# A decoder layer on eight cores: five tiles projected under the load of w_in, gates first, sample state in a stage of its own, 28 transfers in flight

## The chip, the cores and the metric

The kernel runs on the 8 cores of one Trainium2 chip. Each core works on its own data (one prompt of 2048 tokens and 16 of the 128 sample sequences) with the same program, and the cores don't talk to each other. The metric is the device time of the slowest core, in microseconds (us); lower is better.

## The reference, cut to what matters

One layer of a hybrid decoder for a prompt group and a sample group:

```python
a = rmsnorm(h, norm_mix)
u, vg, q, k, vm, o, zi, zf = split(a @ w_in)        # 6 x 512 columns and 2 x 4 gate columns
y_gm = gelu(u) * (W_s @ layernorm(gelu(vg)) + b)    # gMLP: causal 128x128 mixing, 4 heads
hm, state = mlstm(q, k, vm, zi + b_i, log_sigmoid(zf + b_f), state)   # chunk after chunk
y_ml = sigmoid(o) * rmsnorm(hm)                     # 4 heads of 128
h = h + concat(y_gm, y_ml) @ w_out
h = h + square(relu(rmsnorm(h) @ w_up)) @ w_down    # 1024 -> 4096 -> 1024
h = h + sigmoid(rmsnorm(h) @ w_ple_gate) * (p @ w_ple_proj)
y = rmsnorm(h)                                      # also returned: new mLSTM states, v rows
```

The mLSTM state (C, n, m) goes from chunk to chunk of the prompt; the sample group (8 tokens a sequence) starts from states given in DRAM.

## The kernel before, in words

A core has 17 tiles of 128 tokens: 16 of the prompt in order, and as tile 7 the sample tile. **Phase one** runs over the tiles: N (norm, transpose), P (projection by w_in, six pieces of 512 columns and the 8 gate columns, each evacuated by ACT or DVE), G (gate rows: log sigmoid, running sum and maximum, exponentials, the weight matrix BIG1), P1 (transposes of q and k, and the gMLP part up to its half of YT), M1 (mLSTM products and the running state CST), M2 (normalise, the other half of YT, output projection by w_out, residual sum in H1, store to hscr), B (norm for the MLP). Groups of three tiles then go through the up stage in 8 chunks (`stage_up`: product with a piece of w_up, relu on ACT, square on DVE and POOL in turn, store to gscr). **Phase two** loads gscr and hscr tile by tile: w_down (`stage_down`), the embedding gate and the final norm (`stage_C`), and the update of the sample states.

All weights come as float32 and are cast to bf16 by DMAs on POOL's queue. w_in is loaded at once, w_out later; w_up comes in pieces of 1 MB through a ring of three buffers, and is kept in DRAM as bf16 (`wub`) for the later groups; w_down and the gate weights are cast into DRAM (`wdb`, `wgb`, `wpb`) in phase one and loaded as the buffers of phase one come free. Other DMAs go through SP's queue.

The order of work is made by a planner, the class `Sched`. Every operation is recorded with its cost, its reads and writes, and a priority: the time of its event in the list `events`. The planner plays the program through: among the operations that are ready on an engine by its reckoning, it takes that with the lowest priority. So the planned times in `base` are priorities and not promises; each engine then executes its list strictly in order, waiting on semaphores. A DMA's landing is reckoned from its bytes (`DMA_RATE`, 330 GB/s). Each queue has `NDMASEM` semaphores that its DMAs use in turn; a DMA waits for the one that had its semaphore before, so for the twelfth DMA back (lines 13 and 361).

What the first tiles need shares memory with later work: `NE = 3` early copies of AT, U, VN, QTOK (in the w_up ring), KTOK, VAUG, SGM, YT and BIG1 (in the buffers of the up stage). In phase two the pieces of w_down (WD) lie over buffers of phase one; the last of WD[1]'s three that are loaded together lies over CST, which the stores `o_Cp` read. WP and the first buffer G lie over H1, which the stores to hscr read.

## Time and profile before

| | before |
|---|---|
| median of 3 runs | 1106.66 us (1098.47 to 1107.08) |
| the profiled execution | 1094.92 us |
| its span on the slowest core | 1093.3 us (other cores 1081.5 to 1092.5) |
| PE / VectorE / ACT / POOL busy | 951.5 / 494.5 / 448.2 / 335.2 us |
| mean granted clock of TensorE | 0.930 |
| moved by DMA | 167.88 MB |

The profile is one execution on its slowest core, in us from its first instruction. PE is TensorE, DVE VectorE, ACT ScalarE; SP issues most DMAs. An engine's busy time does not tell whether it runs at full clock: the granted clock of TensorE stands beside it, as a share of 2.4 GHz. Since one helper records each kind of operation, its line says little (L194 is every matmul group of `mm`, L374 every DMA); what is written and read, and when, says more. Behind an instruction stands how long its engine sat idle before it, and what ended the wait.

### The profile page before, as it was taken

The numbers are of one execution on the slowest core, as the hardware profiler recorded it, in microseconds if no ns is written. First come the engines' busy times: TensorE is split into PE (matmuls) and PEld (weight loads), VectorE is DVE, ScalarE is ACT, GpSimd is POOL, SyncE is SP. The second block draws the span as 40 slices with busy tenths as digits, with TensorE's granted clock in tenths as the row PEclk, the third lists the DMA queues.
The fourth block names the chain that finished last, engine by engine and source line by source line (L and its number), as shares of the span: only waits on it lengthen the run. The fifth ranks groups of instructions, "written<-read, shape, count | busy, mean of one in ns | idle before, by whom it ended". The sixth has DMA issues, their size and how long they took to land.

```text
span 1093.3 us, 17929 instructions; the slowest of 8 cores (1081.5 to 1093.3 us)
## 1 busy us (share of the span) xinstructions
PE 951.5 (87%) x5710; PEld 517.2 (47%) x5710; DVE 494.5 (45%) x1045; ACT 448.2 (41%) x956; POOL 335.2 (31%) x559
## 2 busy tenths in 40 slices
PE   2688679998796999979999999269999999999994
PEld 1244344554463555545555555146444444444441
DVE  1343545553552566646565655002254344443433
ACT  3235545663563665646465653112233222222322
POOL 5311223543423434424444343112112112121211
PEclk9897669999898999989999999589999999999997
DMA  9980175999597967786696378973344445353310
GB/s 169 155 124 1 40 170 145 183 204 267 149 153 114 205 173 184 178 210 157 175 180 188 128 235 209 213 252 110 120 150 160 148 128 169 104 182 112 128 33 38
DMA packets 96992, 167.88 MB, mean 154 GB/s; under 512 B 15984, under 2 KB 76656, under 8 KB 88452
## 3 DMA queue, kind: packets, MB, share of 16 engines
q1 hardware_dynamic: 58420, 124.68, 36.1%
q0 software_dynamic: 38480, 42.06, 26.8%
q8 instruction: 47, 0.77, 0.3%
q14 instruction: 45, 0.37, 0.1%
HBM read 148.67 MB, written 60.07 MB: 191 GB/s over the span
## 4 chain that ended last, share of the span: by engine, by line
PE 71%; DMA 16%; DVE 4%; issue 3%; ACT 2%; POOL 2%; SPq 0%; DVEq 0%; POOLq 0%; ACTq 0%
PE pb L194 63%; PE pb L220 5%; PE pb L217 4%; DMA gscr<-AR 3%; DMA AR<-w_in 3%; DMA AR<-snT 2%; DMA wdb<-w_down 2%; DVE AR L513 2%; ACT AR L483 2%; DMA AR<-sC 2%; DVE AR L503 2%; DMA hscr<-AR 1%; POOL AR L503 1%; DMA AR<-gscr 1%; DMA AR<-xp 1%
## 5 line engine op out<-in xcount | busy, mean ns | idle before, releaser
L194 PE MATMUL pb<-AR 128*128 128x512 bf16 (+4 forms) x4316 | 847.3, 354 | 82.6 <-ACT AR L483 37.4
L194 PEld LDWEIGHTS pb<-AR 128*128 128x128 bf16 x4316 | 407.9, 100 | 462.9 <-issue 125.6
L483 ACT ACTIVATE AR<-pb 128x384 f32<-128x384 f32 (+4 forms) x379 | 193.9, 522 | 405.8 <-PE pb L194 231.3
L503 POOL TENSOR_TENSOR AR<-AR 128x1 f32<-128x1 f32 (+6 forms) x265 | 234.6, 890 | 235.1 <-ACT AR L483 122.7
L483 ACT ACTIVATE AR<-AR 128x1024 bf16<-128x1024 f32 (+2 forms) x255 | 170.8, 682 | 144.7 <-DVE AR L503 48.4
L503 DVE TENSOR_TENSOR AR<-AR 128x384 bf16<-128x384 f32 (+9 forms) x225 | 112.1, 510 | 147.7 <-ACT AR L483 105.5
L509 POOL TENSOR_SCALAR AR<-AR 128x1 f32<-128x1 f32 (+1 forms) x102 | 24.6, 241 | 287.5 <-ACT AR L483 223.3
L513 DVE SCALAR_TENSOR_TENSOR AR<-AR,pb 128x129 f32<-128x129 f32 (+1 forms) x162 | 60.5, 413 | 115.0 <-ACT AR L483 98.0
L217 PE MATMUL pb<-AR 128*128 128x128 bf16 (+2 forms) x824 | 74.3, 229 | 40.0 <-ACT AR L483 27.0
L513 DVE SCALAR_TENSOR_TENSOR AR<-AR 128x128 bf16<-128x128 f32 (+3 forms) x153 | 94.0, 636 | 33.5 <-POOL AR L503 23.6
L503 DVE TENSOR_TENSOR AR<-pb,AR 128x1024 bf16<-128x1024 bf16 (+1 forms) x68 | 73.5, 1086 | 51.1 <-PE pb L217 39.2
L220 PE MATMUL pb<-AR 128*128 128x129 bf16 (+3 forms) x570 | 83.6, 260 | 10.4 <-DVE AR L520 2.6
L217 PEld LDWEIGHTS pb<-AR 128*128 128x128 bf16 (+2 forms) x824 | 59.6, 105 | 64.5 <-issue 49.7
L503 DVE TENSOR_TENSOR AR<-AR,pb 128x512 f32<-128x512 f32 x68 | 46.7, 687 | 80.4 <-PE pb L194 79.2
L220 PEld LDWEIGHTS pb<-AR 128*128 128x128 bf16 (+1 forms) x570 | 59.4, 131 | 39.4 <-issue 18.0
L483 ACT ACTIVATE AR<-pb,AR 128x128 f32<-128x128 f32 (+2 forms) x153 | 45.1, 370 | 73.7 <-DVE AR L520 40.3
L520 DVE COPY AR<-pb 128x258 f32<-128x258 f32 (+4 forms) x87 | 26.1, 317 | 50.5 <-PE pb L220 50.1
L483 ACT ACT_TABLE_LOAD x33 | 42.3, 1283 | 15.2 <-DMA AR<-xp 5.8
L374 POOL DMA_DIRECT2D AR<-pp x16 | 10.0, 627 | 83.7 <-PE pb L217 69.1
L520 POOL CAST AR<-AR 128x512 bf16<-128x512 f32 (+1 forms) x33 | 22.7, 693 | 31.6 <-PE pb L220 15.6
L513 DVE SCALAR_TENSOR_TENSOR AR<-pb,AR 128x128 bf16<-128x128 f32 (+1 forms) x85 | 25.3, 339 | 15.1 <-PE pb L220 14.1
L509 DVE TENSOR_SCALAR AR<-AR 128x512 f32<-128x512 f32 (+2 forms) x51 | 17.5, 343 | 21.1 <-POOL AR L503 10.4
(27 smaller groups left out, 137.4 us busy)
## 6 DMA issues: line engine op xcount, KB each, us to landing
AR<-wub SPq DMA_DIRECT2D x32, 1024.0 KB, 11.5
gscr<-AR SPq DMA_DIRECT2D x136, 128.0 KB, 8.1
AR<-gscr SPq DMA_DIRECT2D x17, 1024.0 KB, 5.2
hscr<-AR SPq DMA_DIRECT2D x17, 512.0 KB, 9.5
AR<-hscr SPq DMA_DIRECT2D x17, 512.0 KB, 5.6
AR<-xp SPq DMA_DIRECT2D x16, 512.0 KB, 6.3
AR<-w_up POOLq DMA_DIRECT2D x8, 1024.0 KB, 17.7
wub<-AR SPq DMA_DIRECT2D x8, 1024.0 KB, 11.1
```

What stands on the lines that cost most here:

```text
L194: ins = e.matmul(out, l, r, start=(start and i == 0), stop=(stop and i == n - 1))
L217: ins = e.transpose(out, x[1], x[2])
L220: ins = e.matmul(out, l, r, start=(i == 0), stop=(i == len(x) - 1))
L374: lambda e, out=o.a, in_=o.b, sem=sem, kw=o.kw: e.dma_start(out=out, in_=in_, **kw).then_inc(sem, 16))
L483: return S.op("act", lambda e: e.activation(out=out, in_=in_, func=func, **kw), aps(in_, bias, scale), aps(out, accum), cost, TABLES.get(f ...
L503: return S.op(eng, lambda e: e.tensor_tensor(out=out, in0=in0, in1=in1, op=op), [in0, in1], [out], c)
L509: return S.op(eng, lambda e: e.tensor_scalar(out=out, in0=in0, scalar1=s1, scalar2=s2, op0=op0, **kw), aps(in0, s1, s2), [out], vcost(eng, ...
L513: return S.op(eng, lambda e: e.scalar_tensor_tensor(out=out, in0=in0, scalar=scalar, in1=in1, op0=op0, op1=op1), aps(in0, scalar, in1), [o ...
L520: return S.op(eng, lambda e: e.tensor_copy(out=out, in_=in_), [in_], [out], vcost(eng, out, [in_], False, True))
```

## The change

- **Five tiles instead of three** are projected while w_in lands. Tile 3's BIG1, U, VN and QTOK and the x of tiles 4 and 5 (XE) lie over the sample state's buffers, which are free until tile 7; BIG1, U, VN, QTOK of tiles 0 to 2 are in the w_up ring, their AT in the up stage's first operand. From tile 5 on U, VN, QTOK and BIG1 are single, as before from tile 3.
- **w_in's pieces come in another order**: gates, q, k, o, v, vg, u (before: u, vg, o, q, k, v, gates). w_out follows them in the queue at once. Early products may use four PSUM banks instead of two (`bM1E`).
- **P1 is split**: the gMLP part is the stage GM; the output projection is split off M2 as stage O.
- **First loads**: the x tiles are chained, each issued after the one before has landed; constants that are needed later come after the fifth x.
- **Sample state**: its products with the carried state (`stage_SQ`, one head at a time) come before M1; the loads of heads 2 and 3 are issued in them.
- **Transfers**: 28 semaphores for each queue instead of 12; the planner reckons casts at 200 GB/s, loads of the first 60 us at half its rate, and some stores with an added latency (25 us for `o_Cp`, 6 for hscr). In `load_second` the load over CST is last; `o_Np`'s store waits for a later time.

The diff, cut to its core:

```diff
-NDMASEM = 12
+NDMASEM = 28
...
+    CAST_RATE = 200e3
+    ALONE = 60.0
...
-                slow = o.nbytes / self.DMA_RATE
+                cast = _dsize(o.a.dtype) != _dsize(o.b.dtype)
+                slow = o.nbytes / (self.CAST_RATE if cast else self.DMA_RATE)
                 if e == "pool":
                     dma_free = max(dma_free, t + cost) + slow
-                    o.fin = dma_free + 2.0
+                    o.fin = dma_free + 2.0 + o.lat
...
+        XE = X.f32(DM)
+        BIG1 = [R.f32(512, "p (h s) -> p h s", h=4) for _ in range(NE)] + [X.f32(512, "p (h s) -> p h s", h=4), BIG1]
+        U = [R.bf(512) for _ in range(NE)] + [X.bf(512), U]
...
+        PARTS = ((3072, 8), (1024, 512), (1536, 512), (2560, 512), (2048, 512), (512, 512), (0, 512))
...
+        x1_ = S.dma(H1[1], TILES[1]["x"], after=[x0_])
+        S.dma(MTF, cmat[CM_MT:CM_MT + 2].rearrange("k p n -> p k n"), after=[x0_])
+        x2_ = S.dma(H1[2], TILES[2]["x"], after=[x1_])
+        x3_ = S.dma(H1[3], TILES[3]["x"], after=[x2_])
+        x4_ = S.dma(XE, TILES[4]["x"], after=[x3_])
+        S.dma(MLGH, mlg.partition_broadcast(128), after=[x4_])
...
+        S.dma(wt8, wsg.rearrange("k p n -> p k n"), after=[x4_])
+        S.dma(T01, cmat[CM_01:CM_01 + 2].rearrange("k p n -> p k n"), after=[x4_])
+        S.dma(RV, rowv.partition_broadcast(128), after=[x4_])
...
+        S.prio = 9.0
+        load_cast(WOUT, w_out.rearrange("(k p) n -> p k n", p=128))
...
-                        S.dma(o_Cp[h], CST[:, h, 0:128])
+                        S.dma(o_Cp[h], CST[:, h, 0:128], lat=25.0)
...
+        def stage_SQ(t, h):
...
+            if h >= 2:
+                S.dma(CSB[:, :, 0:128], sC[:, h, :, :].rearrange("j d e -> d j e"), eng="pool", lat=4.0)
+            cp("dve", CSB[:, :, 128], NCOL[:, h, :])
...
+            S.mm(pq, [(QTD[:, j, :], CSB[:, j, :]) for j in range(16)])
...
-        base[0] = dict(N=2.0, G=44.0, P1=45.0, M1=52.0, M2=62.0, B=84.0)
...
+        M1E = (46.9, 52.0, 58.0, 80.0, 90.0)
+        M2E = (54.0, 60.0, 67.0, 88.0, 99.0)
+        GME = (66.6, 69.0, 71.5, 87.0, 97.0)
+        OE = (73.0, 75.0, 77.0, 96.0, 106.0)
...
+            base[g] = dict(N=(4.0, 6.0, 8.0, 12.0, 16.0)[g], G=(18.0, 22.0, 27.0, 68.0, 78.0)[g], P1=P1E[g], GM=GME[g], M1=M1E[g],
+                           M2=M2E[g], O=OE[g], B=OE[g] + 0.9)
...
+                events.append(((8.0, 16.0, 26.0, 36.0, 46.0, 56.0, 66.0)[part] + (0.0, 0.4, 0.8, 20.4, 29.0)[g], stage_P,
...
-            T0 = 96.0 + T_TILE * (g - 4)
+            T0 = 100.0 + T_TILE * (g - 5)
...
-            for c in range(3):
+            for c in range(2):
                 load_wd(1, c)
+            S.dma(WG.rearrange("p k n -> p (k n)"), wgb, eng="pool")
             S.dma(WP.rearrange("p k n -> p (k n)"), wpb, eng="pool")
-            S.dma(WG.rearrange("p k n -> p (k n)"), wgb, eng="pool")
+            load_wd(1, 2)
...
-            S.dma(o_Np.rearrange("h d -> d h"), NPC, eng="pool", allow_slow_non_contiguous=True)
+            S.dma(o_Np.rearrange("h d -> d h"), NPC, eng="pool", after=S.last_pe(), allow_slow_non_contiguous=True)
```

## Rows read from the trace of the kernel before

**Rows 1.** The page's 40 slices of 27.3 us: PE's busy tenths.
```profile
PE   2688679998796999979999999269999999999994
```

**Rows 2.** Stretches: length, busy us of PE, PEld, DVE, ACT, POOL; clock, DMA share, GB/s.
```profile
663.00:703.00 40.00, 17.70 (x106) 9.84 (x103) 10.47 (x22) 7.40 (x21) 9.93 (x15) 0.76 0.88 169
...
0.00:80.00 80.00, 45.05 (x237) 20.96 (x237) 23.57 (x42) 23.52 (x37) 27.33 (x107) 0.91 0.97 153
80.00:160.00 80.00, 56.94 (x308) 32.26 (x308) 37.23 (x111) 38.61 (x97) 19.79 (x34) 0.67 0.29 62
160.00:680.00 520.00, 486.10 (x3214) 281.57 (x3213) 284.15 (x641) 285.14 (x647) 210.89 (x293) 0.96 0.79 180
745.00:1093.00 348.00, 332.19 (x1750) 162.06 (x1750) 143.19 (x239) 90.36 (x151) 65.06 (x106) 0.98 0.37 119
```

**Rows 3.** DMA issues of the first 60 us: count, KB each, median us to landing.
```profile
AR<-w_in POOLq DMA_DIRECT2D x1, 1024.0 KB, 58.7
...
AR<-xp SPq DMA_DIRECT2D x4, 512.0 KB, 11.6
...
AR<-w_in POOLq DMA_DIRECT2D x1, 16.0 KB, 57.8
```

**Rows 4.** Timeline, first 50 us: start, us, instruction, count; idle before it and releaser.
```profile
14.32 0.70 SPq L374 DMA_DIRECT2D AR<-mlg  x1
...
19.78 3.57 PE L194 MATMUL pb<-AR 128*128 128x512 bf16 x8 [7.94 <-DMA AR<-w_in]
...
30.17 0.43 DVE L509 TENSOR_SCALAR AR<-AR 128x512 f32<-128x512 f32 x1 [4.63 <-DMA AR<-mlg]
...
43.15 7.07 PE L194 MATMUL pb<-AR 128*128 128x512 bf16 x32
```

**Rows 5.** Timeline of three stalls in phase one, same columns.
```profile
277.30 0.28 DVE L520 CAST AR<-AR 128x16 bf16<-128x16 f32 x2 [13.79 <-DMA AR<-snT]
...
279.42 5.90 PE L194 MATMUL pb<-AR 128*128 128x512 bf16 x16 [10.90 <-DVE AR L503]
...
342.10 8.18 PE L194 MATMUL pb<-AR 128*128 128x129 bf16 x64 [10.08 <-DMA AR<-sC]
...
478.04 0.62 POOL L374 DMA_DIRECT2D AR<-wdb  x1 [12.60 <-DMA wdb<-w_down]
...
482.06 1.01 PE L217 MATMUL pb<-AR 128*128 128x128 bf16 x8 [5.87 <-ACT AR L483]
```

**Rows 6.** Timeline of the passage to phase two, same columns.
```profile
678.34 0.69 DVE L503 TENSOR_TENSOR AR<-AR,pb 128x512 f32<-128x512 f32 x1 [1.04 <-PE pb L194]
...
682.48 20.77 SPq L374 DMA_DIRECT2D gscr<-AR  x6
...
701.43 0.53 POOL L374 DMA_DIRECT2D AR<-wdb  x1 [27.21 <-DMA o_Cp<-AR]
...
703.54 4.61 PE L194 MATMUL pb<-AR 128*128 128x384 bf16 x16 [22.71 <-ACT AR L483]
...
704.09 0.59 SPq L374 DMA_DIRECT2D hscr<-AR  x1
...
718.30 0.62 POOL L374 DMA_DIRECT2D AR<-wpb  x1 [10.25 <-DMA hscr<-AR]
...
720.41 1.87 PE L194 MATMUL pb<-AR 128*128 128x256 bf16 x8 [7.45 <-ACT AR L483]
```

**Rows 7.** SP's waits, 655 to 745 us: us in total, times, longest.
```profile
SPq L343 <- DMA gscr<-AR: 46.1, 9, 13.6
```

**Rows 8.** DMA issues of 655 to 745 us, columns as in rows 3.
```profile
gscr<-AR SPq DMA_DIRECT2D x24, 128.0 KB, 9.7
...
o_Cp<-AR SPq DMA_DIRECT2D x4, 64.0 KB, 26.8
```

**Rows 9.** Stretches of 5 us in the passage, columns as in rows 2.
```profile
680.00:685.00 5.00, 0.83 (x6) 0.29 (x3) 0.00 (x0) 0.27 (x2) 0.00 (x0) 0.84 1.20 286
...
690.00:695.00 5.00, 0.00 (x0) 0.00 (x0) 0.00 (x0) 0.00 (x0) 0.00 (x0) 0.50 0.75 137
```

174 lines of the change are left out of this document (89 added, 85 removed).

## The prediction

> **What bounds the kernel now.** Look first at PE's row in the page's 40 slices of 27.3 us: most are at 9, and there are three holes, the first six slices (0 to 160 us), slice 13 (around 335 us) and slices 26 and 27 (683 to 738 us) [rows 1]. So read time by stretch next [rows 2]. From 160 to 680 us PE is busy 486.1 of 520 us and from 745 us on 332.2 of 348: there only less work would help, and the change takes no matmul away. From 0 to 80 us it is busy 45.05 us at a mean granted clock of 0.91, from 80 to 160 us 56.94 us at 0.67, a mixture of the levels 1.2 GHz (0.5) and 2.4 GHz (1.0). That is about 45.05 x 0.91 + 56.94 x 0.67 = 79 us of work at 2.4 GHz in 160 us; **81 us are lost there**. In the same table the DMA share is 0.97 in the first stretch and 0.29 in the second: the queues are full while w_in lands, and then nearly idle while the gate and memory chains of tiles 0 to 3 run with nothing beside them.
>
> Why so? The transfers say it [rows 3]. The six large pieces of w_in are issued by 7 us; the first lets PE start at 19.78 us [rows 4], the last, issued at about 6.2 us with 58.7 us to landing, is there at about 65 us. The gate columns are 16 KB but are queued last, and land 57.8 us after their issue at 9.3 us, at 67 us. So no tile's gate stage (G) can start before 67 us, and M1, M2 and the output projection of every tile come after G. Only three tiles' projections are there to fill the wait: 32 matmuls of 512 columns take 7.07 us [rows 4], 0.221 us each, so a piece gives three tiles 3 x 8 x 0.221 = 5.3 us of work and the pieces come (65 - 19.8)/5 = 9.0 us apart.
>
> Then the stalls in the middle, by PE's own timeline: 10.90 us behind VectorE, which sat 13.79 us on the load of the sample state's normaliser [rows 5]; 10.08 us for a load of sC; 5.87 us after POOL sat 12.60 us on a w_down cast before it could issue its next load. Together 26.9 us.
>
> Last, the passage from the first phase to the second [rows 6]. POOL stands at the issue of a WD load for 27.21 us because its buffer lies over CST, which o_Cp's store still reads. POOL also squares every second tile of the up stage, ACT's next relu waits for that, and PE waits 22.71 us for ACT. SP in turn issues six gscr stores over 20.77 us, and the residual store of the last tile, whose sum VectorE had finished at 679.0 us, leaves at 704.09 us, behind them. G's first buffer and WP lie where that residual was: both loads wait for this store, POOL with WP's for 10.25 us, and PE waits another 7.45 us. Idle time: 22.71 + 7.45 = 30.2 us. Half of SP's delay is the ring of 12 semaphores: in this stretch it waited 46.1 us, nine times, for gscr stores [rows 7].
>
> **The change, part by part.**
>
> *Start.* Five tiles instead of three are projected under w_in, gates first. A piece then gives 5 x 8 x 0.221 = 8.8 us of PE work per 9.0 us; two tiles' large pieces, 2 x 48 x 0.221 = 21.2 us, move into time in which PE waited. G of tiles 0 to 2 can run from about 15 us on, M1 from v's landing (the fourth large piece, about 20 + 3 x 9.0 = 47 us), instead of from 67. GM is split off P1, so only it waits for the last two pieces. I cost the start by what is still lost. Until the first large piece: 17 us (between 12, if the chained x loads leave w_in more of the queues, and 20 as now). While w_in lands: 4 us (0 to 10). From there until tile 5 and the first up chunk give PE a filler, some 40 us of chains of five tiles: 14 us (5, or at the rate of 80 to 160 us, where 42 us of 80 are lost, 21). At the lower clock: 8 us (3 to 8). Sum 43 us, bounds 20 and 59. The cover is DMA's: w_out follows w_in in the queue and w_up's pieces follow it into the stretch where the share is 0.29, so up chunks are there when PE runs dry; if they are not, the 14 becomes 21. **Start: 81 - 43 = 38 us saved, between 22 and 61.**
>
> *x loads and constants.* They are chained now, each x after the one before, and MLGH, wsg, T01, RV and CS after the fifth. Four x loads in flight together took 11.6 us at the median [rows 3]; one alone should take less, and as half of the SP queue's traffic of that time is moved behind them I estimate half, 5.8 us each: the fifth x is there at 29 us and the constants before 50 us, which the o piece and GM can bear. It costs nothing then; at 11.6 it does (a rival below).
>
> *Sample state.* The products with the state are their own stage, 10 us of plan ahead of M1, and the loads of heads 2 and 3 go with them. PE's wait was 10.08 us and the lead is about that; I take 8 (0 to 10.1), as the landing of a cast varies. The normaliser's load still stands behind two state loads in POOL's queue and its copy still in VectorE's order. What moves is the plan: casts are reckoned at 200 instead of 330 GB/s, two pieces of 1.05 MB are 4 us later in it, so the copy stands later. 4 us of 10.9 (0 to 10.9). The w_down case shifts in the same way, one piece of 2.1 MB by 4 us: 3 of 5.87 (0 to 5.9). **Middle: 15 us, between 0 and 27.**
>
> *Passage.* The load over CST is now the last of its group, and the planner reckons o_Cp's landing 25 us late (26.8 at the median now [rows 8]), so POOL gets it after its other work; o_Np's store of many short packets leaves the stretch. With 28 semaphores SP doesn't wait for the twelfth store back. Then the last residual leaves at about 680 instead of 704 and G's buffer fills some 20 us earlier. What remains: WP's load still waits for that store (10.25 us now), and wdb and wgb bring 9 MB in which every store shares. I leave 8 of 30.2 us: **22 us saved**, between 0 and 30.
>
> Here the trace shows little room in DMA at first: from 680 to 685 us its share is 1.20, with PE busy 0.83 of 5 us [rows 9], and the gscr stores of the passage take 9.7 us at the median [rows 8]. The Trainium skill ("DMA: Bandwidth & Descriptors", section "Queues, rings and completion order") says that each DMA engine takes turns between the queue rows that have work, a packet at a time. By it sixteen more transfers in flight on SP's one row get no larger share, and the passage would stay as long as its bytes: that speaks against this part, and by it the sum would be the first rival's, 1049 us. The trace agrees only in part: from 690 to 695 us the share is 0.75 at 137 GB/s while POOL and SP held issues back; by this row the sum is 1032 us.
>
> *Sum.* 38 + 15 + 22 = 75 us off the profiled execution's 1094.92 (span 1093.3 and 1.6 around it): 1020. The median of the three runs is 1106.66, 11.7 above the profiled one; for a median I add these: **1032 us**.
>
> **Rivals.**
>
> *The passage is bound by bytes.* POOL and SP no longer stand still, but the stores land as late as before. For it: a share of 1.20 as the hole begins [rows 9], 0.88 over it. Against it: that share carries 169 GB/s from 663 to 703 us, less than the 180 of the phase before [rows 2]. It saves 5 instead of 22: 1049 us.
>
> *Late constants.* If a chained x takes 11.6 us, the fifth lands at 5.8 + 4 x 11.6 = 52 us and MLGH, which took from 14.32 to 30.17 us [rows 4], at 68. VectorE takes its work in order, the product with MLGH stands before G and M1 of later tiles, and PE waits for PSUM behind them: the chains start where they do now, only with five tiles projected. Start saves 12: 1058 us. Against it: one transfer in flight, not four.
>
> *The gates do not help.* The chain of five tiles through one RW, one QCS and one CST is as long as the w_in wait, and start saves nothing: 1070 us. For it: PE at a clock of 0.67 from 80 to 160 us, waiting for one engine after another. Against it: that stretch had no projection left to fill it.
>
> *Slower.* The w_up pieces are issued on POOL into buffers that now hold BIG1, U, VN and QTOK of tiles 0 to 2. If an issue stands in front of work that frees its buffer late, POOL is held as at 701 us [rows 6], 22 us of PE each time. It decides from four such blocks: 4 x 22 = 88 us, more than 75 + 11. Against it: the buffers are free once GM of tile 2 is through, which the plan has 8 us before the up stage (71.5 and 79.9), and the planner places an issue by what it waits for.
>
> **How the numbers follow.** Forecast 0.55 (own range 1008 to 1046), bytes 0.14, constants 0.16, no help from the gates 0.06: all of them are faster by over 1% (under 1095.6), about what a measurement of this kernel can tell from no change, 0.91 in sum. Several of the rivals at once and nothing in the middle ends within 1%: 0.05. Blocks on POOL: 0.04. The range reaches from 1003, the forecast with start at its upper bound and a little of the rest, to 1070, and leaves out about 0.15.
>
> **What would show it.** Right: the gates' landing within 20 us of the start; PE busy over 7 of 10 us from 25 to 65 us; M1's first scores before 60 us; the DMA share from 80 to 140 us over 0.7; no POOL wait for o_Cp over 10 us; the last hscr store within 5 us of its sum. Wrong: VectorE or ACT waiting for MLGH, wsg or xp for over 10 us before 60 us (constants); PE idle over 20 us in the passage with POOL free (bytes); POOL held at AR<-w_up (slower). A clock of 0.67 or less over the 80 us after w_in's landing would say that the chains are still alone.

## The result and the profile after

The changed kernel takes **1073.38 us** (median of four runs, 1066.09 to 1100.2), against 1106.84 for the kernel before run beside it: **ratio 0.9707, 95% interval 0.963 to 0.9785**. The one run at 1100.2 is a slow one, in which the cores of one die show a granted clock of 0.90 to 0.92 where the others show 0.94, and the ratio leaves such runs out. The forecast was 1032 us, in a range up to 1070. Profiled execution against profiled execution it is 1094.92 to 1066.09, a gain of 28.8 us where the sum had 75.

The page of the changed kernel, PE's and the DMA engines' busy tenths in 40 slices, here of 26.6 us, and under them stretches (length, busy us of PE, PEld, DVE, ACT, POOL; clock, DMA share, GB/s):

```profile
PE   1769886998999899999999999479999999999993
DMA  9990099989799748795569588862665354443410
...
0.00:80.00 80.00, 42.10 (x258) 23.67 (x259) 18.48 (x47) 28.85 (x61) 14.83 (x97) 0.85 1.00 166
80.00:160.00 80.00, 70.49 (x436) 37.70 (x434) 52.05 (x128) 46.84 (x102) 39.81 (x56) 0.96 0.36 77
160.00:680.00 520.00, 487.22 (x3156) 283.09 (x3156) 262.89 (x623) 281.60 (x634) 202.68 (x288) 0.94 0.80 191
663.00:703.00 40.00, 24.01 (x172) 17.04 (x171) 5.55 (x10) 8.70 (x22) 8.30 (x14) 0.79 0.88 295
```

Beside [rows 1] the hole at slice 13 has closed and the one at the passage is shallower; the start is as ragged as before. Beside [rows 2] the surprise is the first 80 us: five tiles are there to be projected, and PE does less, 42.10 us at a granted clock of 0.85 instead of 45.05 at 0.91. The gain comes in the next 80 us (70.49 at 0.96, where it was 56.94 at 0.67).

**An account by work done.** Stages end at different times in each kernel, so I compare them by work. Over stretches of 5 us, PE's busy time times its granted clock is work (in us at full clock, 2.4 GHz), and the rest of the stretch is lost. All kernels below do the same matmuls (909 to 914 us of work in sum), so a mark of work is about the same place in the program, and the time at which it is reached is the mark plus what was lost until then. Each number is the median of the eight cores of one profiled execution:

```
lost us until work of      79    102    166    514    600    end   passage (514 to 600)
kernel before            77.7   82.5   82.6  123.0  159.6  178.8   37.3
changed kernel           50.4   55.9   69.8   99.9  127.2  146.7   27.5
```

In the changed kernel work 102 is reached at 102 + 55.9 = 158 us, where the start ends; work 514 at 614 us, ahead of the passage; work 600 at 727 us, behind it. So the start had saved 26.6 us by work 102, and **gave 13.8 back by work 166**: 12.8 kept, 38 forecast. The middle (166 to 514) saved 40.4 - 30.1 = 10.3 us, 15 forecast. The passage saved 9.8, 22 forecast. Behind it nothing moved. The cores of one execution scatter (the changed kernel's passage from 26.5 to 31.1), and the middle, which most experiments leave as it is, came out between 19 and 37 in them; so small differences there mean nothing.

**The start**, timeline of the changed kernel (start, us, instruction, count; idle before it and what ended that), and DMA issues in stretches of it (count, KB each, median us to landing):

```profile
25.37 3.40 PE L199 MATMUL pb<-AR 128*128 128x512 bf16 x8 [3.67 <-DVE AR L527]
...
40.31 0.33 SPq L381 DMA_DIRECT2D AR<-mlg  x1
...
49.36 0.43 DVE L516 TENSOR_SCALAR AR<-AR 128x512 f32<-128x512 f32 x1 [9.82 <-DMA AR<-mlg]
...
62.28 0.69 DVE L510 TENSOR_TENSOR AR<-AR 128x512 bf16<-128x512 f32 x1 [11.96 <-DMA AR<-cmat]
...
66.08 3.81 PE L225 MATMUL pb<-AR 128*128 128x128 bf16 x12 [8.26 <-DVE AR L537]
...
131.57 2.73 POOL L381 DMA_DIRECT2D AR<-w_up  x3 [4.96 <-PE pb L222]
...
165.28 4.28 PE L199 MATMUL pb<-AR 128*128 128x384 bf16 x16 [5.46 <-DMA AR<-w_up]
...
AR<-xp SPq DMA_DIRECT2D x5, 512.0 KB, 8.4
...
AR<-w_in POOLq DMA_DIRECT2D x1, 16.0 KB, 5.5
```

The gates land 5.5 us after their issue instead of 57.8 [rows 3]. But the chained x take 8.4 us each at the median, not 5.8: the fifth is there at 40.3 us, where the next transfer, mlg, is issued. VectorE stands 9.82 us for mlg and then 11.96 us for the masks (cmat), until 62.28 us, with the gate chains of tiles 0 to 2 behind it. And w_up's first piece is issued at 131.57 us: after w_out has landed at about 78 us the DMA engines are nearly idle for 50 us (the fourth and fifth slice of the page's row), and PE later waits 5.46 us for w_up.

**The passage**, same columns, and SP's waits from 640 to 740 us (us in total, times, longest):

```profile
657.69 20.00 SPq L381 DMA_DIRECT2D gscr<-AR  x8
661.41 0.69 DVE L510 TENSOR_TENSOR AR<-AR,pb 128x512 f32<-128x512 f32 x1 [1.04 <-PE pb L199]
...
678.31 0.34 SPq L381 DMA_DIRECT2D hscr<-AR  x1
...
686.59 0.63 POOL L381 DMA_DIRECT2D AR<-wpb  x1 [14.72 <-DMA hscr<-AR]
...
688.49 5.28 PE L199 MATMUL pb<-AR 128*128 128x256 bf16 x24 [13.67 <-ACT AR L490]
...
712.23 7.94 PE L199 MATMUL pb<-AR 128*128 128x512 bf16 x31 [7.00 <-DMA AR<-gscr]
...
SPq L350 <- DMA gscr<-AR: 45.7, 16, 11.2
```

POOL's 27.21 us for o_Cp [rows 6] are gone. What was to go with the ring of 12 semaphores has not gone: SP still waits 45.7 us for gscr stores (46.1 in [rows 7]), eight stores still take it 20.00 us, and the residual's store leaves 16 us after its sum is done (662.1 to 678.3). POOL then stands 14.72 us behind it, where it stood 10.25.

### The profile page after: what moved, and what is told of

It reads as the page before. It is cut to its first block, busy times and chain, and to the rows that moved or that the text cites. A ratio compares the mean times of both kernels' runs of the same rounds, so it can differ in the third digit from the quotient of the medians.

```text
span 1064.5 us, 17871 instructions; the slowest of 8 cores (1052.7 to 1064.5 us)
## 1 busy us (share of the span) xinstructions
PE 951.4 (89%) x5710; PEld 519.3 (49%) x5710; DVE 479.0 (45%) x1042; ACT 452.5 (43%) x960; POOL 329.6 (31%) x559
## 4 chain that ended last, share of the span: by engine, by line
PE 72%; DMA 16%; DVE 4%; issue 3%; ACT 3%; POOL 1%; SPq 1%; DVEq 0%; POOLq 0%; ACTq 0%
PE pb L199 64%; DMA gscr<-AR 5%; PE pb L225 5%; DMA AR<-xp 4%; PE pb L222 3%; DMA AR<-w_up 3%; ACT AR L490 2%; DMA AR<-cmat 2%; DVE AR L520 2%; DMA AR<-gscr 1%; DVE AR L510 1%; DVE AR L537 1%; DMA hscr<-AR 1%; SPq L381 1%; ACT L490 1%
## 5 line engine op out<-in xcount | busy, mean ns | idle before, releaser
L510 DVE TENSOR_TENSOR AR<-AR 128x384 bf16<-128x384 f32 (+6 forms) x222 | 96.2, 440 | 154.9 <-ACT AR L490 123.8
L516 POOL TENSOR_SCALAR AR<-AR 128x1 f32<-128x1 f32 (+1 forms) x102 | 21.0, 206 | 285.6 <-ACT AR L490 250.1
L222 PE MATMUL pb<-AR 128*128 128x128 bf16 (+1 forms) x824 | 73.3, 226 | 38.2 <-ACT AR L490 23.9
L520 DVE SCALAR_TENSOR_TENSOR AR<-AR 128x128 bf16<-128x128 f32 (+3 forms) x153 | 88.6, 604 | 40.9 <-POOL AR L510 22.4
L225 PE MATMUL pb<-AR 4*128 4x128 f32 (+3 forms) x570 | 84.0, 260 | 15.6 <-DVE AR L537 11.3
L222 PEld LDWEIGHTS pb<-AR 128*128 128x128 bf16 (+1 forms) x824 | 59.7, 105 | 64.9 <-issue 46.8
L510 DVE TENSOR_TENSOR AR<-pb,AR 128x1024 bf16<-128x1024 bf16 (+1 forms) x68 | 73.4, 1085 | 35.8 <-PE pb L222 28.4
L225 PEld LDWEIGHTS pb<-AR 128*128 128x128 bf16 (+1 forms) x570 | 59.8, 133 | 43.6 <-issue 24.1
```

Of the source, the lines that this page charges most:

```text
L222: ins = e.transpose(out, x[1], x[2])
L225: ins = e.matmul(out, l, r, start=(i == 0), stop=(i == len(x) - 1))
L510: return S.op(eng, lambda e: e.tensor_tensor(out=out, in0=in0, in1=in1, op=op), [in0, in1], [out], c)
L516: return S.op(eng, lambda e: e.tensor_scalar(out=out, in0=in0, scalar1=s1, scalar2=s2, op0=op0, **kw), aps(in0, s1, s2), [out], vcost(eng, ...
L520: return S.op(eng, lambda e: e.scalar_tensor_tensor(out=out, in0=in0, scalar=scalar, in1=in1, op0=op0, op1=op1), aps(in0, scalar, in1), [o ...
```

## The experiments

All ratios are to the kernel before, run on the same chip beside them. The account goes on in this table, to which the sections below refer:

```
lost us until work of      79    102    166    514    600    end   passage
changed kernel           50.4   55.9   69.8   99.9  127.2  146.7   27.5
e_sem12                  50.9   57.3   69.5  100.5  128.5  147.4   27.9
e_lat                    53.0   56.7   72.6  102.1  130.6  149.4   27.0
e_early                  45.8   50.9   67.2   93.7  122.1  140.4   27.5
e_truth                  30.9   32.9   55.3   86.7  117.1  136.6   28.6
e_wu                     50.3   55.3   60.2   89.1  117.6  136.8   28.4
e_gscr                   50.9   55.9   68.5  101.9  122.2  142.0   22.1
e_pass                   48.8   53.9   67.4   97.4  121.4  140.3   22.2
e_all                    44.3   48.6   63.2   99.4  123.3  141.6   23.6
e_bytes                  51.6   57.0   69.2   94.7  101.4  119.7    7.0
e_bytesonly              51.6   57.7   73.5  100.7  116.0  135.2   14.9
e_gatelast               78.0   80.8   92.6  129.2  154.7  172.9   25.9
e_gatelast2              77.4   97.5  104.5  131.2  155.7  174.9   24.7
e_gatelast3              70.1   90.4   97.6  122.9  150.4  169.2   26.0
e_sqlate                 53.1   59.1   75.6  115.9  143.1  161.8   27.5
e_sqlate2                48.7   53.5   66.3  102.0  129.8  148.2   27.0
e_full                   31.6   33.8   41.7   66.0   85.0  104.7   20.0
e_best                   33.5   36.4   39.7   58.7   68.6   87.2    7.1
```

### Is it the ring of semaphores?

The changed kernel with the ring set back:

```diff
-NDMASEM = 28
+NDMASEM = 12
```

> The changed kernel with 12 semaphores for each queue again; the order of all work stays the same. If the ring of 12 semaphores held SP in the passage, as the prediction has it, PE idles 8 us more there and the ratio goes to 0.978 or above. Theory now (SP's waits for gscr stores are dependencies between stores of one tile, whose regions in DRAM the planner takes to overlap): SP's waits for gscr in the passage stay at 40 to 55 us, the time within 3 us of the changed kernel, ratio 0.968 to 0.974.

The span and every stage are those of the changed kernel (passage 27.9, median core 1056.7 against 1058.1 us), and SP waits the same 45.7 us for gscr stores. Its four runs (1062.31, 1068.54, 1089.08, 1091.37) scatter too widely for a ratio; the two lower ones lie beside the changed kernel's 1066.09 and 1068.31. So **28 semaphores bring nothing** as the kernel stands, and the reading of SP's 46.1 us as half the ring's was wrong. (Whether the ring would hold SP once its other waits are gone was not run.) What SP waits for stands in the planner: `_intervals` splits an access into rows only up to `limit=64`, a tile's column block in gscr has 128 rows, and so it is kept as one extent from the first row to the last. The eight chunk stores of a tile, which touch different columns, then count as writing over each other, and each waits for the landing of the one before.

### The passage: planner's waits, POOL, or bytes

First that limit alone:

```diff
-    def _intervals(pairs, limit=64):
+    def _intervals(pairs, limit=128):
```

> The changed kernel, with regions in DRAM split to 128 rows, so that stores of different chunks of one tile to gscr no longer count as overlapping. Theory (each chunk's stores wait for the landing of the same tile's store before, and SP, in order, holds the last residual's store and G's load behind them): SP's waits for gscr in the passage fall from 45.7 us to under 15, the last residual's store is issued within 6 us of its sum (16 us now), POOL's wait for it falls from 14.7 to under 8 us, 5 to 12 us faster than the changed kernel, ratio 0.960 to 0.966. Rival (the passage is bound by bytes): the waits move to POOL and VectorE, idle PE in the passage stays at 20 us or more, ratio 0.968 to 0.974.

The median is 1071.94, the ratio 0.9664 (0.9569 to 0.9758), the passage falls from 27.5 to 22.1. SP's waits from 640 to 740 us in this run, the line that answers to the 45.7 us above, and PE's timeline of the passage:

```profile
SPq L350 <- DMA gscr<-AR: 2.4, 3, 1.1
```
```profile
687.04 15.61 PE L199 MATMUL pb<-AR 128*128 128x256 bf16 x104 [10.85 <-ACT AR L490]
...
707.64 27.60 PE L199 MATMUL pb<-AR 128*128 128x512 bf16 x176 [4.99 <-DMA AR<-gscr]
```

The wait of 45.7 us was the planner's, and it is gone. The limit holds for every region, so the whole order is planned anew, but the stages ahead of the passage are as they were (68.5 and 101.9 us lost, where it was 69.8 and 99.9). Yet PE still waits 10.85 us for ACT and 4.99 for gscr: only 5 us came back. The next suspect was POOL, which stands behind the residual's store. The planner was told that this store lands 20 us after its issue, so that wpb's load goes behind the squares:

```diff
-            S.dma(t["hs"], H1[g % NH1], lat=6.0)
+            S.dma(t["hs"], H1[g % NH1], lat=(20.0 if g == 16 else 6.0))
```

> Two edits of the planner, both for the passage: the regions of gscr are kept apart (the store of one chunk of a tile no longer waits for the landing of the chunk before it), and the residual store of the last tile is told to land 20 us after its issue, so that the load of the next weight (wpb), which waits for it, stands behind the squares in POOL's queue. Theory: in the changed kernel two things hold the passage, SP's 45.7 us behind gscr, and POOL, which stood 14.72 us at the load of wpb while ACT waited 14.35 us for POOL's next result and PE 13.67 us for ACT. With the first alone the time lost between work 514 and 600 was 22.1 us and PE still waited 10.8 us. With both, the wait of POOL for hscr before the squares is gone, PE's longest wait in 660 to 720 is under 6 us, and the time lost there falls to 12 to 17 us; the ratio to the kernel before is 0.955 to 0.965. Rival: POOL's wait only covers one that comes just as late (the sum's chunks back from gscr, 5.0 us of PE's wait in the run with the first edit alone): then 20 to 22 us stay lost and the ratio is that of the first edit alone, 0.966.

1062.79 us, 0.9668 (0.9645 to 0.9691), passage 22.2: the theory of POOL falls, the rival holds. POOL's wait for hscr is gone and PE waits as long as before. The timeline says for what, and the chain of work that ended last shows one instruction of SP by itself; the last line is the 50 us of the passage as a stretch:

```profile
699.22 0.43 DVE L510 TENSOR_TENSOR AR<-AR 128x256 bf16<-128x256 f32 x1 [12.73 <-DMA gscr<-AR]
...
699.26 0.86 POOL L510 TENSOR_TENSOR AR<-AR 128x256 bf16<-128x256 f32 x1 [11.72 <-DMA gscr<-AR]
...
700.27 3.57 PE L199 MATMUL pb<-AR 128*128 128x256 bf16 x16 [10.51 <-ACT AR L490]
...
682.46 8.65 SPq L381
...
655.00:705.00 50.00, 35.00 (x250) 23.82 (x249) 12.45 (x26) 14.80 (x33) 16.84 (x26) 0.90 1.01 317
```

VectorE and POOL wait for a chunk's buffer, whose store is on its way; one issue on SP takes 8.65 us; and the DMA engines are busy for the whole 50 us at 317 GB/s (0.88 at 289 GB/s in the same stretch of the changed kernel). This suggests that **with the planner's waits gone the passage is bound by bytes.** (The Trainium skill, "HBM Reference", section "Specifications (TRN2)", gives about 358 GB/s as one core's share with both cores of a domain streaming; the 317 measured over 50 us lies below that.) The test: 6 MB of weights that are needed only later, three of the four pieces of w_down's second half, wgb, wpb and nfin, are taken out of their place and held until the last group's seventh chunk is multiplied.

```diff
+        def load_third():
+            lp = S.last_pe()
+            for c in range(3):
+                load_wd(1, c, lp)
+            S.dma(WG.rearrange("p k n -> p (k n)"), wgb, eng="pool", after=lp)
+            S.dma(WP.rearrange("p k n -> p (k n)"), wpb, eng="pool", after=lp)
...
+        events.append((T_C - 8.0, load_third, ()))
```

> As the run with the two edits of the passage, and the loads of the second half of w_down, of wgb, wpb and nfin (6 MB) are held back until the last group's seventh w_up chunk is multiplied. Theory: with the planner's waits gone the passage is bound by bytes: from 655 to 705 us the DMA engines were busy 1.01 of the time at 317 GB/s, a 128 KB chunk store took 12 to 22 us to land, one issue on SP 8.65 us, and VectorE waited 12.73 us for a chunk's buffer. 6 MB less there is 19 us of that transfer time: chunk stores land in under 10 us, VectorE waits under 4 us for one, PE's 10.5 us wait goes, and the loss between work 514 and 600 falls from 22.2 to 8 to 15 us; ratio 0.953 to 0.961. Rival: the held-back weights are then late themselves: PE waits 6 us or more for wdb or wgb between 715 and 760 us, the loss stays at 19 to 25 us, ratio 0.965 to 0.97.

1049.16 us, **0.9525** (0.9464 to 0.9587), and the passage costs 7.0 us instead of 22.2, a little less than the 8 to 15 that were expected. The same stretch and PE's only wait of over 2 us there:

```profile
655.00:705.00 50.00, 44.55 (x327) 31.44 (x325) 10.69 (x21) 15.13 (x36) 14.76 (x23) 0.93 0.58 199
...
684.89 22.13 PE L199 MATMUL pb<-AR 128*128 128x512 bf16 x146 [3.98 <-DMA AR<-gscr]
```

The held-back weights came in time. Was it bytes all along, then, and the planner's waits harmless? The same move in the changed kernel, without the two edits of the planner:

> The changed kernel with the 6 MB held back, the planner's two edits of the passage not made. Theory A (two causes in a row: SP's waits for gscr, then the bytes; only with both gone does the time fall): SP still waits 40 us or more for gscr from 640 to 740 us, but each landing it waits for comes sooner (stores landed in 7.9 us rather than 12 to 22 with the bytes moved), so the loss in the passage falls from 27.5 to 14 to 22 us; ratio 0.957 to 0.966. Theory B (the bytes were all): SP's waits for gscr fall under 20 us and the loss to 7 to 11 us as with all three edits; ratio 0.948 to 0.956. Theory C (the waits hold it whatever the bytes): 25 to 28 us, ratio 0.968 to 0.973.

1050.78 us, 0.9558 (0.9515 to 0.9601), passage 14.9. By the passage and by SP's waits this is theory A; the ratio alone lies where A and B meet and could not tell them apart. SP still waits for each store, but a store now lands in 5.8 us at the median (9.0 in the same 50 us of the changed kernel). The two lines show SP's waits from 640 to 740 and the issues from 650 to 700 us:

```profile
SPq L350 <- DMA gscr<-AR: 41.4, 17, 8.4
...
gscr<-AR SPq DMA_DIRECT2D x20, 128.0 KB, 5.8
```

So both hold the passage: of its 27.5 us the bytes alone give 12.6 back, the limit alone 5.4, all three edits together 20.5. The ring gives nothing, and POOL's wait gave nothing where it was taken out (with the limit raised and the bytes still there).

### The start: late constants, or an order planned on landings that did not come

Three ways of handling the constants. e_lat tells the planner that mlg, the masks and the gate weights land late, and moves no transfer; e_early moves them, behind the first x; e_truth tells the planner the landings of the x loads too:

```
e_lat     S.dma(MLGH, ..., after=[x4_], lat=18.0)    wsg and T01: lat=27.0
e_early   S.dma(MLGH, ..., after=[x0_])              wsg and T01: after=[x0_]
e_truth   x1_ lat=4.0, x2_ to x4_ lat=3.0, MLGH lat=6.0, wsg, T01, RV lat=15.0, x5 lat=16.0
```

> The changed kernel, with the planner told that MLGH lands 18 us, wsg and T01 27 us later than it reckons; no transfer is moved, only VectorE's order is made again. Theory (VectorE stood in front of late constants, 9.8 us for MLGH and 12.0 us for T01, with G and M1 of the first tiles queued behind): both waits fall below 3 us each, PE's work done by 80 us rises from 35 to at least 43 us at 2.4 GHz, and the kernel is 6 to 12 us faster than the changed one, ratio to the kernel before 0.960 to 0.966. Rival (w_in's landing or the chain of tiles sets the pace, the waits were slack): work by 80 us stays at 35 to 38, ratio 0.968 to 0.974.

1069.65 us, 0.9728 (0.9653 to 0.9803). VectorE's waits are gone and work by 80 us rises from 35.7 to 41.9, but the loss is 53.0 by work 79 and 56.7 by work 102: given back, at the sixth x, which the plan still had early:

```profile
70.27 1.06 ACT L490 ACTIVATE AR<-AR 128x1024 bf16<-128x1024 f32 x1 [9.31 <-DMA AR<-xp]
...
72.56 7.03 PE L199 MATMUL pb<-AR 128*128 128x512 bf16 x24 [8.70 <-ACT AR L490]
```

> The changed kernel with MLGH, wsg and T01 issued after the first x instead of after the fifth. Theory of late constants: MLGH and T01 have landed before 30 us, VectorE's two waits go, but x of tiles 1 to 4 come some 3 us later each; work by 80 us at least 41 us, 4 to 10 us faster than the changed kernel, ratio 0.961 to 0.967. Rival (the SP queue as a whole is the limit while w_in lands): what the constants gain the x tiles lose, ACT's waits for xp grow from 13.4 to over 20 us, ratio 0.968 to 0.975.

1063.61 us, 0.9683 (0.9621 to 0.9746); 5.0 us less lost by work 102. Having the constants sooner mostly moves the wait to the front: VectorE stands 8.12 us for the masks, until 34 us, and PE's first large piece, which waits for VectorE and not for w_in, starts at 36.00 instead of 25.37 us.

```profile
34.13 0.69 DVE L510 TENSOR_TENSOR AR<-AR 128x512 bf16<-128x512 f32 x1 [8.12 <-DMA AR<-cmat]
...
36.00 3.57 PE L199 MATMUL pb<-AR 128*128 128x512 bf16 x8 [9.80 <-DVE AR L527]
```

> The planner is told when the transfers of the start really landed in the changed kernel: the second to fifth x 8 to 10 us apart, the logit gains 9 us, the gate weights, the masks and the row vectors 20 us after issue, the sixth x later still. It moves no transfer, only the order in which the engines meet the data. Theory: the start is lost at instructions that stand in an engine's order ahead of ready work, because the plan took their data for landed: DVE stood 9.82 us for the logit gains and 11.96 us for the masks, ACT 13.4 us in all for x. With the gains and masks alone told true the work done by 80 us rose from 35.7 to 41.9 us but ACT then stood 9.31 us for the sixth x and it was given back. With all told true I expect 41 to 43 us of work by 80 us, no wait of over 5 us on DVE or ACT for a transfer in 20 to 80 us, and 40 to 48 us lost by work 102 (the changed kernel: 55.9); ratio 0.96 to 0.967. Rival: the data are late in themselves, and the order only moves the wait: 53 to 57 us lost by work 102, ratio 0.97 to 0.974.

1055.8 us, **0.9598** (0.9565 to 0.9632). Here the start is as it was meant; stretches of 20 us, and beside them those of the changed kernel:

```profile
20.00:40.00 20.00, 17.71 (x98) 10.35 (x96) 6.26 (x20) 10.02 (x24) 1.56 (x6) 1.00 1.06 188
40.00:60.00 20.00, 17.63 (x117) 10.00 (x116) 7.65 (x17) 11.47 (x25) 0.78 (x3) 0.91 1.09 168
60.00:80.00 20.00, 20.00 (x128) 10.25 (x126) 11.52 (x26) 8.69 (x22) 4.79 (x10) 1.00 0.86 151
```
```profile
20.00:40.00 20.00, 14.99 (x87) 7.83 (x88) 7.03 (x16) 8.71 (x19) 1.64 (x6) 0.91 1.09 193
40.00:60.00 20.00, 11.43 (x66) 6.35 (x64) 0.97 (x6) 4.70 (x10) 0.78 (x3) 0.74 1.09 166
60.00:80.00 20.00, 12.89 (x80) 7.37 (x81) 7.84 (x19) 9.20 (x24) 0.00 (x0) 0.74 0.85 151
```

The transfers flow as they did (the last two columns), yet 55.8 us of work are done by 80 us instead of 35.7, more than I had expected (41 to 43), and 32.9 us are lost by work 102 instead of 55.9. **That these loads land late costs little in itself; that the work on them stood in VectorE's and ScalarE's order ahead of ready work cost 23 us by work 102.** The constants alone, told true in e_lat, gave none of it: the x tiles belong to it. Why did the plan have them early? It reckons an x chained on SP in the first 60 us at 512 KB / 330 GB/s x 2 + 2 us, with its small terms 5.6 us; the chip took 8.1 to 10.3. Five in a chain are 28 us in the plan and landed at 40.3.

Between work 102 and 166 another 22.4 us are lost (13.9 in the changed kernel), so 14.5 of the 23 us are left: w_up's first piece goes out at 112.46 us, and only 40% of the DMA engines' time is used from 100 to 120 us. That is the next cause.

### What was given back: w_up's pieces

```diff
-                load_cast(buf, w_up_v[:, :, c * 512:(c + 1) * 512], after=S.last_pe())
+                load_cast(buf, w_up_v[:, :, c * 512:(c + 1) * 512], after=S.last_pe() if c > 2 else ())
```

> The first three pieces of w_up lose the edge that puts their load behind the last TensorE instruction planned so far; their buffers still set when they may start. Theory: the stretch 80 to 130 us has a DMA share under 0.13 and w_up's first load is issued at 131.57 us because of that edge and of the buffers that tile 2 holds; PE then waits 5.46 us for w_up at 165 us, and 14 us are lost between work 102 and 166. If the edge holds them, the first issue moves to 80 to 110 us, PE waits under 1 us for w_up, and the loss between work 102 and 166 falls to 6 to 10 us; ratio 0.963 to 0.968. If the buffers hold them (the pieces' buffers are free only when tile 2's mix is done), the first issue stays at 125 to 132 us, the loss stays at 13 to 15 us, and the ratio at 0.97.

1053.9 us, **0.9585** (0.9557 to 0.9613), and 4.9 us lost between work 102 and 166 instead of 13.9. POOL's issues and the stretch of 80 to 100 us:

```profile
78.89 0.94 POOL L381 DMA_DIRECT2D AR<-w_up  x1 [36.68 <-DVE AR L520]
...
122.38 0.98 POOL L381 DMA_DIRECT2D AR<-w_up  x1 [0.54 <-POOL AR L527]
...
131.52 0.97 POOL L381 DMA_DIRECT2D AR<-w_up  x1 [2.52 <-DVE AR L520]
...
80.00:100.00 20.00, 19.14 (x118) 9.53 (x116) 9.12 (x24) 10.56 (x24) 5.45 (x11) 0.98 0.37 53
```

Both answers were partly right: the edge held the first piece (131.57 to 78.89 us), and the third goes out at 131.52 us even without it. That the buffers hold the other two is read from the kernel and not tested. One piece early was enough to take 9 us.

### Gates first

The rival "the gates do not help" was tested by landing them last. The plain edit changes the load's order alone:

```diff
-        for gi_, (c0, n) in enumerate(PARTS):
+        for gi_, (c0, n) in enumerate(PARTS[1:] + PARTS[:1]):
```

> The changed kernel with the gate columns of w_in landing last instead of first, nothing else. Theory of the prediction: gates first lets the gate chains of the first tiles run while w_in lands. Without it, the chain of each of the first three tiles starts only after 58 us, when the last piece has landed: work by 80 us falls from 35.7 to under 32 us, the loss by work 102 rises from 55.9 to 65 to 80 us, ratio 0.978 to 0.992. Rival (gates do not help, since DVE stands behind the logit gains and the masks until 62 us anyway): 52 to 60 us lost by work 102, ratio 0.967 to 0.975.

1094.35 us, 0.9955 (0.9934 to 0.9975). But this overstates it: the projection's PSUM banks rotate in the order in which the parts are written down, so every projection stood behind the gates, and PE waited 29.63 us for them:

```profile
73.02 0.57 PE L199 MATMUL pb<-AR 128*128 128x8 bf16 x16 [29.63 <-DMA AR<-w_in]
```

The second try writes the parts in the order of landing (gates at 64 us of plan, gate chains from 66, head mixes from 72).

```diff
-            base[g] = dict(..., G=(18.0, 22.0, 27.0, 68.0, 78.0)[g], ...)
+            base[g] = dict(..., G=(66.0, 68.0, 70.0, 86.0, 95.0)[g], ...)
-                events.append(((8.0, 16.0, 26.0, 36.0, 46.0, 56.0, 66.0)[part] + ..., stage_P,
+                events.append(((64.0, 8.0, 16.0, 26.0, 36.0, 46.0, 56.0)[part] + ..., stage_P,
-        M1E = (46.9, 52.0, 58.0, 80.0, 90.0)
+        M1E = (72.0, 76.0, 80.0, 90.0, 99.0)
```

> The changed kernel with the gate columns landing after the six large pieces and the first five tiles' projection written in that order too (gates last), with the gate chains, the head mixes and what follows them moved behind. Theory: projecting five tiles while w_in lands and having the gates first are two separate gains. Then the projections fill 20 to 70 us (40 us of work or more by 80 us, changed kernel 35.7), but the gate chains start only at about 70 us and stand bare behind them: 20 us or more of PE waits for the gate chain between 70 and 120 us, 65 to 80 us lost by work 102 (55.9), 78 to 92 by work 166 (69.8), ratio 0.978 to 0.992. Rival: gates first is worth little here, since the changed kernel's own chains were held by the logit gains and the masks until 62 us: 52 to 62 us lost by work 102, 64 to 74 by work 166, ratio 0.966 to 0.975.

1098.79 us, 1.0002 (0.997 to 1.0034). It is no test either: PE stood 17.83 us at the masks' transposes, and w_up's first pieces were written down ahead of the head mixes, so the mixes of the first three tiles read buffers that held w_up by then. The third puts both behind:

```diff
-                    tl = max(tl, 72.0 + 0.1 * c)
+                    tl = max(tl, 81.0 + 0.1 * c)
-        events.append((30.0, setup3, ()))
-        events.append((40.0, setup4, ()))
+        events.append((62.0, setup3, ()))
+        events.append((63.0, setup4, ()))
```

> Gates last again, with the projections of five tiles, then the masks' transposes, then the gates in TensorE's order, and the first w_up pieces planned at 81 us, behind the head mixes. Theory: the projections now fill the stretch from 17 to 80 us (45 us of work or more by 80 us; changed kernel 35.7, the second try 33.2), but the gate chains of five tiles stand bare behind them: PE waits 20 us or more for other engines' chains between 75 and 140 us, 75 to 95 us lost by work 166 (69.8 in the changed kernel), ratio 0.977 to 0.995. Rival: gates first is worth little, the projections being what counted: 62 to 74 us lost by work 166, ratio 0.964 to 0.975.

1092.17 us, 0.9962 (0.993 to 0.9994). Now the start up to 80 us is as good as the changed kernel's (35.8 us of work, 35.7), not the 45 that I expected, as PE still waits 11.69 us for the masks; but the chains stand bare behind it:

```profile
60.00:100.00 40.00, 35.88 (x189) 16.72 (x190) 15.79 (x30) 12.66 (x21) 12.18 (x17) 0.93 0.43 71
100.00:140.00 40.00, 27.23 (x159) 17.86 (x158) 22.39 (x68) 22.41 (x56) 15.91 (x19) 0.63 0.00 1
```

97.6 us are lost by work 166, 27.8 more than with the gates first (part of it by w_up's pieces, which go out at 141.74 us) and 15.0 more than in the kernel before. The rival falls: in this kernel, with its late masks, five tiles projected without early gates are worth nothing. The other half, early gates with three tiles, was not run, so the two parts' shares stay open.

### The sample state

The products put late, with the first two heads' loads left early (those of heads 2 and 3 are written in `stage_SQ` and move with the products):

```diff
-                    events.append((bs["P"] + (14.4, 14.6, 19.0, 23.0)[h], stage_SQ, (t, h)))
+                    events.append((bs["P"] + (24.1, 24.2, 24.3, 24.4)[h], stage_SQ, (t, h)))
```

> The changed kernel with the sample tile's four products against the state put back to where the mixing of the tile begins (24 us after its projection instead of 14.4 to 23), the state's loads left early. Theory: the time saved in the middle, 10 us between work 166 and 514 (40.4 to 30.1), comes from this move, since the second pair of heads is loaded only when the first pair's buffers are read, and was what PE waited 10.08 us for before. Expected: PE or DVE waits of 6 to 10 us for sC around 340 us are back, 37 to 42 us lost between work 166 and 514, ratio 0.976 to 0.982. Rival: the gain came from the loads (the head sums and the state asked for earlier, the casts held back less) and not from the order: 29 to 32 us, ratio 0.968 to 0.973.

1076.13 us, 0.979 (0.9752 to 0.9828), with a wait of PE for sC of 10.7 us and 40.3 us lost between work 166 and 514. But here the sum that adds the products to the numerator comes ahead of them and adds what the buffer held. e_sqlate2 has them at 23.6 to 23.9, ahead of that sum.

> The changed kernel with the four state products at 23.6 to 23.9 us after the tile's projection (14.4 to 23 in the changed kernel), still ahead of the sum that adds them, so that the work is that of the changed kernel. Theory: PE waits 8 to 12 us for the second pair of heads of sC around 340 us, as before (10.08 us), or DVE does, and 36 to 42 us are lost between work 166 and 514 (changed kernel 30.1, before 40.4); ratio 0.974 to 0.982. Rival: the early load alone is enough, the products may stand late: 28 to 33 us, ratio 0.967 to 0.973.

1071.57 us, 0.9736 (0.9707 to 0.9766); 35.7 us lost in the middle, and no wait for sC among the larger ones of PE or VectorE. As the middle scatters from 19 to 37 in kernels that leave it as it is, this settles nothing on the products' place: what the move is worth by itself stays open, between 0 and 6 us. What the run does show is that PE need not wait for sC with the products at 23.6 us: the loads of heads 2 and 3 go out at 299.77 and 303.49 us there, at 295.49 and 298.18 in the changed kernel.

### Together

The early constants and the passage's two edits:

> The constants behind the first x instead of the fifth (alone: 6 us less lost, ratio 0.968), with the two edits of the passage. If the stages add up, the lost time at the end is that of the changed kernel, 146.7 us, less 6 for the start and less 10 to 15 for the passage: 126 to 131 us, a span of about 1040 us in the median core and a ratio of 0.952 to 0.962, the fastest so far. Rival: what is saved early is given back in the passage or in the tail behind it (as the constants' early landing was given back at the sixth x): lost 135 to 142 us, ratio 0.963 to 0.967.

1060.87 us, 0.9651 (0.9628 to 0.9674): the rival. 7.3 us were saved by work 102, 5.1 of them are left at the end. Then true landings, w_up's edge, the limit and the residual's landing:

> Four edits of the planner's beliefs together: the landings of the start told true, the first three pieces of w_up without their edge behind TensorE, the regions of gscr kept apart, the last residual store told to land late. Singly, in lost time against the changed kernel: the first saved 23 us by work 102 but gave 8 back by work 166 (w_up's pieces, issued at 112 to 159 us, and the sixth x), the second saved 9 between work 102 and 166, the last two 5 in the passage. Theory: the loss given back was w_up's, so together they keep it: 38 to 47 us lost by work 166 (changed kernel 69.8, the first alone 55.3, the second alone 60.2), 20 to 24 us in the passage, 112 to 122 us at the end, ratio to the kernel before 0.935 to 0.947. Rival: with tiles projected sooner the chains of VectorE and ScalarE (DVE was busy 18.29 of 20 us at 80 to 100 us in the first alone) set the pace up to work 166 whatever w_up does: 50 to 56 us lost by work 166, 122 to 130 at the end, ratio 0.948 to 0.958.

1025.62 us, **0.9333** (0.9304 to 0.9361). 41.7 us are lost by work 166, inside the theory's 38 to 47: with w_up's first piece issued at 71.12 us the truth about the start keeps what it gained. The end is better than expected (104.7, not 112 to 122), by a middle of 24.3. Last, the 6 MB held back as well:

> The four edits of the planner's beliefs (0.9333 together) with the 6 MB of weights held back until the seventh chunk of the last w_up group. Theory: start and passage are separate, so the 20 us still lost in the passage with the four edits fall to 7 to 10 as they did in the run with the bytes held back (22.2 to 7.0): 91 to 96 us lost at the end (104.7), ratio to the kernel before 0.918 to 0.927. Rival: with the start shortened the end is met by other loads and the held-back weights come late: PE waits 4 us or more for wdb or wgb, 100 us or more lost, ratio 0.929 or more.

**1008.93 us** (1005.08 to 1011.06), **0.9182** (0.9158 to 0.9206), the fastest of all, 8% under the kernel before and 5.4% under the changed one by the two ratios. PE's row of its page has neither hole left, and 50 us of the passage are nearly full:

```profile
PE   2997979999979899999999999899999999999993
...
640.00:690.00 50.00, 47.35 (x310) 29.36 (x308) 9.08 (x23) 8.87 (x24) 13.63 (x21) 1.00 0.72 251
```

## Why the prediction was wrong, point by point

The direction held, and so did where the time lies: start, three stalls, passage. What failed is how much of it the change reaches.

- **Start, 38 us forecast, 12.8 kept.** The part that gates first and five tiles would fill the w_in wait was right: without gates first 27.8 us go (part of them by w_up's pieces), and with the plan told true 41.7 us are lost by work 166 (e_full), where the forecast had 43. Two steps failed. The first is "It costs nothing then", of the x loads and constants: it rested on 5.8 us for a chained x, half of 11.6; a chained x took 8.4 at the median, and the fifth x landed at 40.3 instead of 29 us. The rival "late constants" named the mechanism and the place, VectorE in order behind MLGH; it missed that the cure is in the order rather than in the landings. That its price (start saves 12) is what was measured is luck: without w_up's edge and with the constants as late as ever the start keeps 22.4 (82.6 - 60.2, e_wu). The second step is "w_up's pieces follow it into the stretch where the share is 0.29, so up chunks are there when PE runs dry": an edge behind TensorE's last instruction held the first piece until 131.57 us, and 9 us went there. The forecast had written the price of that case beside it (14 becomes 21), but the two losses came on top of each other. By work 166 the true order alone gives 14.5 us (e_truth), w_up's edge alone 9.6 (e_wu), both together 28.1 (e_full): with both mended the start saves 40.9 us, a little over the 38 of the forecast.
- **Middle, 15 us forecast, about 10 measured.** The stalls of [rows 5] are gone, all three; which part of the change took away which was not told apart by a run. Some small ones are new: after four table loads of ACT the changed kernel waits 3.98 us at 367.92, and PE's granted clock, 1.00 ahead of it, is 0.50 (1.2 GHz) from 370 to 380 us. The size was off by less than the scatter of this stage.
- **Passage, 22 us forecast, 9.8 measured.** o_Cp went as forecast. "Half of SP's delay is the ring of 12 semaphores" was wrong: SP waited for the landing of stores that the planner took to overlap. So "the last residual leaves at about 680 instead of 704" failed in what matters: it left 16 us behind its sum, not 5. The first rival, bytes, was right about the next bound: from 655 to 705 us the DMA share was 0.88 at 289 GB/s in the changed kernel, and it became 1.01 at 317 once the planner's waits were out (e_pass). With both removed 7.0 us are left, where the forecast left 8. Letting more stores be in flight gave 5 us (e_gscr), and fewer bytes then 15 more (e_bytes). The Trainium skill's rule on arbitration ("DMA: Bandwidth & Descriptors", section "Queues, rings and completion order"), which the prediction set against this part, fits that in the main; e_sem12 does not test it, since there the planner's waits and not the ring set how many stores were in flight.
- **The check list.** Gates within 20 us: yes. PE over 7 of 10 us from 25 to 65 us: no, 11.43 of 20 from 40 to 60. M1's first scores before 60 us: the trace does not tell them from other products of 128 columns, but the first product that takes them on (129 columns) comes at 77.48. DMA share over 0.7 from 80 to 140 us: no, 0.13. Residual within 5 us: no. VectorE over 10 us for MLGH, wsg or xp before 60 us: nearly, 9.82 for mlg; the 11.96 are for the masks, which the list did not name. The list told the failures apart. The chances did not allow for several steps failing at once: the rivals were priced one at a time, and late constants and a passage that stays came together, with w_up's pieces on top. Of the rival on the other side nothing came: POOL's wait ahead of w_up's first issue was 4.96 us.

## What to carry to other kernels

When a program orders its engines by a plan, read what the plan believes of each transfer and compare it with the landings in the trace: work that is ready but written behind a late operand is lost, and telling the plan the truth moved no byte and gave 23 us by work 102, though only 10 of them were left at the end until w_up's edge went too. When a wait is to be removed, find the dependence that makes it before counting the gain; the same wait can come from a ring, from overlapping regions or from bandwidth, and here the number of semaphores was none of it. And when a stage is freed of waits, sum its bytes: the passage went from waiting to 317 GB/s, and moving weights out of it gave most of the time.

## What the runs showed of the hardware

- A 512 KB x load of the changed kernel, one at a time on SP's queue beside the casting load of w_in on POOL's, took 8.1 to 10.3 us, while the very first one took 3.5 us. One at a time, four are there at 31.9 us; four in flight together took no more than 13.4 us each in the kernel before (11.6 at the median [rows 3]).
- Issues of x on SP took 0.33 to 0.39 us in the changed kernel. In the passage of e_pass, with the DMA engines busy 1.01 of the time, one issue of a gscr store took 8.65 us, with no wait that the list of SP's waits shows. What held it is not shown.
- The same 16 KB of gate columns landed after 5.5 us when queued first and after 65.8 us when queued behind the six large pieces (e_gatelast; 57.8 in the kernel before).
- In the third gates-last run PE had 27.23 us of short matmuls in 40 us, waiting for one engine after another, and its mean granted clock was 0.63, a mixture of 1.2 and 2.4 GHz; in e_best's passage, busy 47.35 of 50, it was 1.00. So that thin stretch cost twice. Not every one does: in e_early from 20 to 40 us PE was busy 5.80 of 20 us, and its granted clock was 1.00.
